# A two-layer streaming encoder step on one core: MLA heads of the 64-row tile merged, routing reordered, matmuls of the identity in three waits of TensorE

## The chip, the cores and the metric

The kernel runs on 1 core of one Trainium2 chip. The metric is the device time of one execution in microseconds; lower is better. The times before are those of three runs.

## What is computed

One inference step of two layers, in fp32, for 576 token rows: 512 rows of a prompt and 64 rows of a running sample whose 512 earlier rows lie in caches. Cut to its core:

```
layer 0: forgetting attention (8 heads) and stick-breaking attention (8 heads), one joint output projection
layer 1: multi-head latent attention (MLA, 16 heads): q, k and v projected from low-rank latents,
         a rotary part beside them, softmax under a block-causal mask
after each: x <- LayerNorm(alpha * x + sublayer(x))
channel mixer of both layers: 4 groups of 8 experts; the best group, then the best 2 experts in it;
         each expert is silu(x w_gate) * (x w_up) @ w_down, 1024 -> 256 -> 1024
outputs: the new x for prompt and sample, and the new cache rows
```

## The kernel before

The rows are held in five tiles: t = 0 to 3 of 128 prompt rows and t = 4 of the 64 sample rows. In the profiled execution the stages follow one another so: the attention of layer 0 (0 to 288 us), the output projection, norm and routing of layer 0 (`MixOut`, L1171, 289 to 392), its mixture of experts (`mixture`, L1684, 384 to 643), `combine` and the latents (L2002, to 745), MLA attention (745 to 972), `MixOut` of layer 1 (974 to 1062), its mixture (1062 to 1326) and the last combine (to 1367).

*Attention.* `attention` (L408) serves both layers; with `mla` it runs 8 pairs of heads. A pair is cut into `UNITS` = 10 units: unit u is head u%2 and tile u//2. On TensorE a pair runs through `turn(u)` (L673, transposes the probabilities of unit u), `values` (L684, at u = 3, 5, 7, 9), `scores(u + 4)` (L645, `LEAD` = 4) and those steps of the next pair's projections that `MLA_AFTER` (L394) puts behind u: {"q": -1, "q4": 0, "k": 2, "v": 4, "t4": 6, "t": 8}. On ScalarE the order behind u is `turn_out(u)` (L862, copies the transposed block out of PSUM), `exponent(u + 3)` (L854) and `copies(u)` (L784, the half of the projected step that ScalarE copies); on VectorE `logits(u + 3)` (L1006), `even(u + 2)` (L1029), `finish` (L1040, the attended rows) and its copies. The next turn waits for the `turn_out` of the one before it (`probsT_used`). A unit of the 64-row tile uses 64 partitions of two PSUM banks.

*Output projection and routing.* `MixOut` takes the tiles in the order 4, 0, 1, 2, 3 (`TURN`; numbers t of routing count in this order). The weights are split in a high and a low part, so a product is three matmuls (L210 to L212). Of each tile follow the norm, transposes (`turn_x`, L1300) and router logits (L1312). On VectorE `add_bias` and `choose` find the two experts of each row; `hot_done` releases `ranks(n)` on TensorE (L1324, L1327), which counts the rows ahead of each row for each expert; `seat(n)` (L1478 and the lines behind it) turns the counts to places and writes one-hot rows `hot_p` (128x64) and `hot_s` (128x32) of each tile and choice; `listed` releases `own_lists(n)` (L1335), and `row_lists` makes the lists of tokens from it. n = 0 stands for the first three tiles in turn, n = 1 for the last two. VectorE's order at the end is: choose(3), seat(0), add_bias(4), choose(4), seat(1).

*Weights.* An expert has 2 MB of gate and up weights and 1 MB of down weights. They stream through six slots each (`DEEP`). SP issues them in program order: two gate_up slots (`first`, `first + 1`) early in the out projection; when its last matmul is done (`y_ready` = 5) the further slots 0 to 4, gate_up and down in turn; when all logits are done (`logit_done` = 5) gate_up 5 and down 4 and 5 (L1238 to L1262, with L1133 and L1145 as the lines of the DMAs). From then on each load waits for its slot (`gu_used`, `dn_used`, L1771 to L1792). The second prefetch, from `y_ready` on, is four gate_up slots and six of down, 14 MB.

*Mixture.* GpSimd gathers 64 rows of each expert's list by an indirect DMA (L1816), TensorE transposes them (L1870), multiplies by gate and up (L1880) in two column groups, transposes the hidden rows, multiplies by down (L1897); GpSimd scatters the result (L1827). 30 experts are unrolled; a loop (L1847 to L1851) takes the last ones in trips of two, and there the column of indices is copied first (`column`, L1806). `combine` waits for all scatters.

Of the kernel before, what the change touches and what calls it, by code (L numbers as in the profile page):

```python
# [15 lines left out]
ALU = mybir.AluOpType  # L16
# [3 lines left out]
P = 128  # L20
# [193 lines left out]

def banks(k, first, count):

    return k.psum[:, first:first + count, :].rearrange("p b n -> p (b n)")
# [176 lines left out]
MLA_AFTER = {"q": -1, "q4": 0, "k": 2, "v": 4, "t4": 6, "t": 8}  # L394
# [13 lines left out]
def attention(k, mla, m, gates=None):  # L408
# [4 lines left out]
    PAIRS, SB_PAIRS = 8, 4  # L413
    tag = "mla" if mla else "ab"
    with ExitStack() as c:
# [45 lines left out]
        before_evened = 0 if mla else UNITS * SB_PAIRS  # L461
# [8 lines left out]
        def room_free(sem, p, u):  # L470
            return (sem, UNITS * p + u - 3 if u >= 4 else UNITS * p)
        bank_t, bank_o = banks(k, 4, 1), banks(k, 5, 1)
        proj = banks(k, 6, 2)
# [25 lines left out]
        values_at = range(3, UNITS, 2) if mla else range(2, UNITS, 2)  # L499
# [6 lines left out]
        def sync(sp):  # L506
# [12 lines left out]
            def load_past(p, par, fox):  # L519
# [5 lines left out]
                if fox:  # L525
                    fox_p = p - SB_PAIRS
                    if fox_p >= 2:
                        hold(sp, passed, (s["bias_ready"], UNITS * (fox_p - 1)))
                    for h in range(2):
                        sp.dma_start(cumk[par][h], k.cum_d[bass.ds(2 * fox_p + h, 1), :].to_broadcast([P, KEYS])).then_inc(s[f"cumk_in{par}"], 16)  # L530
# [56 lines left out]
        def tensor(pe, last_latent=None):  # L587
# [57 lines left out]
            def scores(p, par, u):  # L645
                h, t, rows, lo, width = unit_of(u)
                n = UNITS * p + u
# [6 lines left out]
                elif u >= LEAD:  # L654

                    used = u - 3 + (u % 2) if u >= UNITS - 2 else u - 4
                    hold(pe, passed, (s["scored"], n - u + used + 1), *([(s["kp_lo"], p + 1)] if u == UNITS - 2 and not mla else []))
                at_t = slice(t * P, t * P + rows)
                if mla:
# [13 lines left out]
            def turn(p, u, kind):  # L673
                _, t, rows, _, _ = unit_of(u)
                n = UNITS * p + u

                hold(pe, passed, (s["probs_ready"], n + 1) if kind == "sb" else (s["evened"], n + 1 - before_evened), (s["probsT_used"], n))
                for b in range(BLOCKS_OF[t]):
                    wide = NEW if b == 4 else P
                    last = nc.tensor.transpose(bank_t[0:wide, b * rows:(b + 1) * rows],  # L680
# [3 lines left out]
            def values(p, par, t):  # L684
# [6 lines left out]
                hold(pe, passed, (s["probsT_used"], UNITS * p + 2 * t + 2), (s["o_done"], n), *([(s[f"vp_in{par}"], of_parity(16, p, par))] if t == 4 and not mla else []))  # L691
# [7 lines left out]
            def pair(p, par, kind, more):  # L699
# [7 lines left out]
                for u in range(UNITS):  # L707
                    turn(p, u, kind)
                    if u in values_at:
                        values(p, par, u // 2 - 1)  # L710
                    if u + LEAD < UNITS:
# [65 lines left out]
        def scalar(act):  # L777
# [66 lines left out]
            def shares(p, u):  # L844

                _, t, rows, _, width = unit_of(u)
                n = UNITS * p + u
# [6 lines left out]
            def exponent(p, u):  # L854
                _, t, rows, _, width = unit_of(u)
                n = UNITS * p + u
# [5 lines left out]
            def turn_out(p, u):  # L862
                h, t, rows, _, _ = unit_of(u)
                n = UNITS * p + u
                hold(act, passed, (s["probsT_ready"], n + 1), (s["o_ready"], NT * p + t - 1 if t >= 2 else NT * p))
                full = min(BLOCKS_OF[t], 4)
                last = copy(probsT[:, t % 2, h, 0:full, 0:rows], bank_t[:, 0:full * rows].rearrange("p (b q) -> p b q", q=rows))
# [4 lines left out]
            def pair(p, par, kind, more):  # L872
# [11 lines left out]
                for u in range(UNITS):  # L884
                    turn_out(p, u)
                    beside(p, par, u, at, split, split_past, twice, keys)
                    if u + LEAD - 1 < UNITS:
# [29 lines left out]
        def vector(dve):  # L917
# [88 lines left out]
            def logits(p, u, kind):  # L1006

                _, t, rows, _, width = unit_of(u)
                n = UNITS * p + u

                hold(dve, passed, (s["scores_ready"], n + 1), *([(s["bias_ready"], n + 1 - UNITS * SB_PAIRS)] if kind == "fox" else []),
# [6 lines left out]
            def stick(p, u):  # L1018

                _, t, rows, _, width = unit_of(u)  # L1020
                n = UNITS * p + u
# [9 lines left out]
            def even(p, u):  # L1031

                _, t, rows, _, _ = unit_of(u)
                n = UNITS * p + u
# [11 lines left out]
            def pair(p, par, kind, more):  # L1046
# [14 lines left out]
                for u in range(UNITS):  # L1061
                    if kind == "sb":
                        if u + 2 < UNITS:
                            stick(p, u + 2)
                    else:
                        if u + LEAD - 1 < UNITS:
                            logits(p, u + LEAD - 1, kind)
                        if u + 2 < UNITS:
                            even(p, u + 2)
                    if u in values_at:  # L1070
                        finish(p, u // 2 - 1, kind)
# [12 lines left out]
        def gpsimd(pool):  # L1084
# [4 lines left out]
            def decay(p, par, u):  # L1089

                h, t, rows, lo, width = unit_of(u)
                n = UNITS * p + u
                fox_p = p - SB_PAIRS
                steps = Steps(pool, s["bias_step"], base=UNITS * fox_p + u, passed=passed)
                hold(pool, passed, *([(s[f"cumk_in{par}"], of_parity(32, fox_p, par)), (gates.tok_e, 4)] if u == 0 else []),
                     room_free(s["scored"], p, u), *([(s["dve_step"], UNITS * p)] if fox_p == 0 and u == 0 else []))
# [6 lines left out]
            def cut(p, u, room, src, fill, done):  # L1103

                _, t, rows, _, width = unit_of(u)
                hold(pool, passed, (s[src], UNITS * p + u + 1))
# [4 lines left out]
            def pair(p, par, kind, more):  # L1111
                if kind == "fox":
                    for u in range(UNITS):
                        decay(p, par, u)
                    return
                for u in range(UNITS):
# [54 lines left out]
class MixOut:  # L1171
# [7 lines left out]
    def __init__(self, k, c, tag, layer, r):  # L1179
# [27 lines left out]
        self.pad, self.blank, self.w_hi_done, self.w_lo_done = (sem(n) for n in "pad blank w_hi_done w_lo_done".split())  # L1207
        self.gmax_done, self.gap_done, self.gexp_done, self.egap_done, self.hot_done, self.ranked, self.listed, self.lists_done, self.tokens_ready = (
            sem(n) for n in "gmax_done gap_done gexp_done egap_done hot_done ranked listed lists_done tokens_ready".split())
# [5 lines left out]
        self.cum = banks(k, 1, 1)[:, 0:(NT + 1) * NE]  # L1215
# [22 lines left out]
    def sync(self, sp):  # L1238
# [1196 lines left out]
```

## Time and profile before

| | us |
|---|---|
| runs shown | 1367.59, 1376.92, 1373.27 |
| median of the runs | 1373.27 |
| the profiled execution | 1369.32 |
| its span | 1367.3 |

The mean granted clock of TensorE in the profiled execution is 0.931 of full speed. TensorE is busy for 84% of the span, VectorE for 50%, ScalarE for 31%, GpSimd for 18%.

How to read the rows: times are microseconds from the start of the span. In rows of a timeline the first number is the start, the second the length from the first start to the last end of the group, then engine, line, operation, output <- inputs, partitions x elements, and x with the number of instructions; in brackets the idle time of the engine before it and what ended that. PE is TensorE, DVE VectorE, ACT ScalarE, POOL GpSimd, SPq SyncE issuing a DMA. An f32 matmul call is two instructions.

### The profile page before, as it was taken

Reading aid. Unit: us, or ns where it says so; the run is one execution under the profiler, and the core shown is the slowest. Engines: PE = TensorE matmul, PEld = TensorE weight load, DVE = VectorE, ACT = ScalarE, POOL = GpSimd, SP = SyncE. Lnnn points to the kernel's source line nnn. Section 1 sums busy time; section 2 is a strip of 40 time slices with the busy share of each in tenths; the row PEclk is TensorE's granted clock in tenths of the full one; section 3 lists DMA queues with packets and bytes.
Section 4 is the critical chain, followed back from the end, with each engine's and each line's share of the span. In section 5 each row is a group of like instructions: output and inputs, shape, how many; then the busy total and the mean of one; then the engine's idle time right before and its main releaser. Section 6 shows DMA issues by size and latency. Waiting matters only on the chain. (4 is left out here: it accounts for less than half of the span.)

```text
span 1367.3 us, 23985 instructions
## 1 busy us (share of the span) xinstructions
PE 1152.9 (84%) x8036; PEld 802.2 (59%) x8036; DVE 687.6 (50%) x1867; ACT 425.0 (31%) x965; POOL 244.9 (18%) x367
## 2 busy tenths in 40 slices
PE   7999999889679988776696999999896799877860
PEld 5888899758545544343455667666586455434430
DVE  6777766675715421221643555555757254222227
ACT  5666666651112110111222444444511121111011
POOL 1222333311032222212100000000010322221123
PEclk9999999989679998999799999999997799999995
DMA  5222333362799999996702200000237999999965
GB/s 188 81 81 79 111 121 113 117 224 115 303 359 376 371 379 373 382 391 239 268 1 90 87 17 16 16 20 14 67 132 287 365 372 369 373 380 381 396 256 198
DMA packets 94686, 290.74 MB, mean 213 GB/s; under 512 B 13744, under 2 KB 24048, under 8 KB 94080
## 3 DMA queue, kind: packets, MB, share of 16 engines
q1 hardware_dynamic: 82720, 265.90, 53.3%
q0 software_dynamic: 10560, 18.90, 4.4%
q10 hardware_dynamic: 1312, 4.72, 0.9%
q8 instruction: 55, 0.90, 0.3%
q14 instruction: 39, 0.32, 0.1%
HBM read 275.91 MB, written 29.29 MB: 223 GB/s over the span
## 5 line engine op out<-in xcount | busy, mean ns | idle before, releaser
L1880 PE MATMUL psum<-w_gu,moe_xgT 128*64 128x256 f32 x1968 | 262.6, 411 | 68.5 <-DMA w_gu<-in_w_gate_up 52.3
L1880 PEld LDWEIGHTS psum<-w_gu,moe_xgT 128*64 128x64 f32 x1968 | 154.2, 146 | 159.5 <-issue 113.3
L1928 ACT ACTIVATE moe_silu<-psum 64x256 f32<-64x256 f32 x64 | 24.1, 377 | 335.5 <-PE psum L1880 294.3
L1953 DVE COPY moe_xgT<-psum 128x512 f32<-128x512 f32 x64 | 44.2, 691 | 163.7 <-PE psum L1870 162.9
L1827 POOL DMA_INDIRECT y_d<-mix,moe_slots x60 | 55.5, 925 | 360.2 <-DVE mix L1966 360.2
L210 PE MATMUL psum<-x_hi,ab_w_hi 128*128 128x288 f32 x384 | 115.5, 301 | 4.4 <-DVE ab_k_tok L978 3.3
L211 PE MATMUL psum<-x_lo,ab_w_hi 128*128 128x288 f32 x384 | 113.4, 295 | 0.0
L212 PE MATMUL psum<-x_hi,ab_w_lo 128*128 128x288 f32 x384 | 113.4, 295 | 0.0
L1961 DVE COPY moe_hidT<-psum 128x128 f32<-128x128 f32 x64 | 18.6, 291 | 141.4 <-PE psum L1888 139.9
L1897 PE MATMUL psum<-w_dn,moe_hidT 128*64 128x512 f32 x352 | 85.1, 604 | 2.2 <-issue 2.2
L1933 ACT ACTIVATE mix<-psum 64x512 f32<-64x512 f32 x64 | 37.7, 589 | 135.2 <-PE psum L1897 135.2
L210 PEld LDWEIGHTS psum<-x_hi,ab_w_hi 128*128 128x128 f32 x384 | 72.1, 188 | 7.5 <-issue 6.7
L211 PEld LDWEIGHTS psum<-x_lo,ab_w_hi 128*128 128x128 f32 x384 | 72.2, 188 | 0.3
L212 PEld LDWEIGHTS psum<-x_hi,ab_w_lo 128*128 128x128 f32 x384 | 72.1, 188 | 0.0
L1966 DVE COPY mix<-psum 64x512 f32<-64x512 f32 x64 | 44.4, 694 | 52.8 <-PE psum L1897 52.8
L859 ACT ACTIVATE mla_probs<-mla_score,mla_small 128x128 f32<-128x128 f32 (+4 forms) x80 | 48.2, 603 | 57.4 <-DVE mla_small L1014 56.4
L1816 POOL DMA_INDIRECT mix<-x_d,moe_tokens x54 | 51.0, 944 | 61.3 <-issue 61.3
L661 PE MATMUL psum<-mla_kh,mla_q 96*128 96x128 f32 (+4 forms) x160 | 59.6, 479 | 0.9 <-DVE mla_q L961 0.9
L1870 PEld LDWEIGHTS psum<-ident,mix 64*128 64x128 f32 x432 | 31.7, 141 | 38.2 <-issue 38.2
L1870 PE MATMUL psum<-ident,mix 64*128 64x64 f32 x432 | 39.1, 232 | 17.1 <-DMA mix<-x_d,moe_tokens 17.1
L2253 PE MATMUL psum<-mix,xT 128*128 128x512 f32 (+3 forms) x160 | 48.0, 459 | 3.4 <-ACT xT L2197 3.3
L211 PE MATMUL psum<-mix_w_lo,mix_mix_hi 128*128 128x512 f32 x128 | 49.8, 389 | 0.0
(334 smaller groups left out, 2220.0 us busy)
## 6 DMA issues: line engine op xcount, KB each, us to landing
w_gu<-in_w_gate_up SPq DMA_DIRECT2D x54, 2048.0 KB, 25.3
w_dn<-in_w_down SPq DMA_DIRECT2D x44, 1024.0 KB, 24.6
xT<-in_w_down SPq DMA_DIRECT2D x20, 1024.0 KB, 22.6
w_gu<-in_w_gate_up SPq DMA_DIRECT2D x10, 1536.0 KB, 20.5
combine_ys<-y_d SPq DMA_DIRECT2D x16, 512.0 KB, 7.1
xT<-in_w_gate_up SPq DMA_DIRECT2D x10, 512.0 KB, 22.7
xT<-cum_d SPq DMA_DIRECT2D x8, 544.0 KB, 6.3
w_q<-in_w_ab SPq DMA_DIRECT2D x8, 512.0 KB, 7.1
```

The source lines that it names most:

```text
L210: nc.tensor.matmul(dst, r32(ah), r32(bh), start=first, stop=False)
L211: nc.tensor.matmul(dst, r32(ah), r32(bl), start=False, stop=False)
L212: return nc.tensor.matmul(dst, r32(al), r32(bh), start=False, stop=last)
L661: last = nc.tensor.matmul(slot(u)[0:rows, 0:min(width, BANK)], q, key[:, 0:min(width, BANK)], start=True, stop=True)
L859: nc.scalar.activation(at_unit(probs, u)[0:rows], at_unit(score, u)[0:rows], ACT.Exp, scale=-1.0, bias=small[0:rows, u % NT, 0:1], accum_o ...
L1816: pool.indirect_dma_start(out=xg[n], out_offset=None, in_=k.x_d[:, :], in_offset=bass.IndirectOffsetOnAxis(ap=idx, axis=0), bounds_check=T ...
L1827: pool.indirect_dma_start(out=k.y_d[:, :], out_offset=bass.IndirectOffsetOnAxis(ap=idx, axis=0), in_=yo[n], in_offset=None, bounds_check=2 ...
L1870: last = nc.tensor.transpose(xtr(s)[:, j * CB:(j + 1) * CB], xg[n][:, j * P:(j + 1) * P], k.ident[side(n), side(n)])
L1880: last = nc.tensor.matmul(gu(s)[h * CB:(h + 1) * CB, 0:EH], xgT[:, s, j, :], gate_up_tile(k.w_gu[n], j)[:, h * EH:(h + 1) * EH], start=(j ...
L1897: last = nc.tensor.matmul(y(s)[h * CB:(h + 1) * CB, :], hidT[:, s, j, :], w_dn[n][:, j, h * BANK:(h + 1) * BANK], start=(j == 0), stop=(j ...
L1966: nc.vector.tensor_copy(yo[n][:, BANK:D], y(s)[CB:P, :]).then_inc(y_dve, 1)
L2253: last = nc.tensor.matmul(z(t)[0:ROWS[t], lo:hi], k.xT[:, j, t * P:t * P + ROWS[t]], k.w_latent[:, j, lo:hi], start=(j == 0), stop=(j == J ...
```

## The change

1. *MLA units.* With `mla` a pair has 9 units; the last (u = 8) holds both heads of the 64-row tile, one head on partitions 0 to 63, the other on 64 to 127. Its scores are four calls that alternate between the two column groups; its five transposes take 128 rows each, and the fifth goes to 128 free columns of bank 1. `MLA_AFTER` moves "k", "v", "t4" and "t" up by one unit; values of the tiles 0 to 3 stand at u = 3, 5, 7, 8.
2. *Prefetch.* A new semaphore `half_done` is raised when the first half (512 columns) of the last tile's out projection is done. SP issues two gate_up slots there; after `y_ready` = 5 the rest in a changed order: down 0, the third gate_up, down 1, 2, 3. The loads behind `logit_done` stay.
3. *Routing.* VectorE's order becomes choose(3), add_bias(4), choose(4), seat(0), seat(1). The counts of the two `ranks` get PSUM banks of their own. The twelve one-hot operations of the first three tiles go from `seat(0)` on VectorE to GpSimd, released by `seated`.
4. *stay_busy.* TensorE multiplies 512 columns of a repeated identity by the identity, into a bank that nobody reads: 12 times at the start of combine 0, 4 times between logits(4) and ranks(1), 7 times behind own_lists(1); the latter two in both layers.
5. *Last indices.* In the scatter loop the copies of the indices are issued ahead of the waits for the results.

```diff
+def stay_busy(k, times):
+    for _ in range(times):
+        k.nc.tensor.matmul(k.psum[:, 7, :].rearrange("p (a n) -> p a n", a=4), k.ident[:], k.ident[:].unsqueeze(1).to_broadcast([P, 4, P]), start=True, stop=True)
...
-MLA_AFTER = {"q": -1, "q4": 0, "k": 2, "v": 4, "t4": 6, "t": 8}
+MLA_AFTER = {"q": -1, "q4": 0, "k": 1, "v": 3, "t4": 5, "t": 7}
...
+    units = UNITS - 1 if mla else UNITS
+    both_heads = lambda u: mla and u == units - 1
...
+                if both_heads(u):
+                    for a, b in ((0, BANK), (BANK, width)):
+                        for h in range(2):
+                            last = nc.tensor.matmul(slot(u)[h * NEW:(h + 1) * NEW, a:b], qh[par][h][0:QW, SEQ:T], kh[par][h][0:QW, lo + a:lo + b],
+                                                    start=True, stop=True)
...
+                    turned = bank_t[0:wide, b * rows:(b + 1) * rows] if b * rows < BANK else turned_new[0:wide, :]
...
+                if both_heads(u):
+                    for b, src in enumerate((bank_t[:, :], turned_new)):
+                        keys_at, rows_at, n_b = (slice(0, P), slice(0, 4), 4) if b == 0 else (slice(0, NEW), slice(4, 5), 1)
+                        last = copy(probsT[keys_at, t % 2, :, rows_at, 0:NEW], src[keys_at, :].rearrange("p (b h q) -> p h b q", b=n_b, h=2))
...
+        rest = [n for n in range(DEEP - 1) if n not in (first, first + 1)]
+        sp.wait_ge(self.half_done, 1)
+        prefetch_gate_up(k, sp, layer, [rest[0], rest[2]])
+
         sp.wait_ge(self.y_ready, NT)
-        rest = [n for n in range(DEEP - 1) if n not in (first, first + 1)]
-        if layer == 0:
-            prefetch_gate_up(k, sp, layer, rest[0:1])
-            rest = rest[1:]
-        for n in range(3):
-            prefetch_down(k, sp, layer, [n])
-            prefetch_gate_up(k, sp, layer, rest[n:n + 1])
-        prefetch_down(k, sp, layer, [3])
+        prefetch_down(k, sp, layer, [0])
+        prefetch_gate_up(k, sp, layer, [rest[1]])
+        prefetch_down(k, sp, layer, [1, 2, 3])
...
+                if i == NT - 1 and n == J - 1:
+                    done.then_inc(self.half_done, 1)
...
         logits(NT - 1)
+        stay_busy(k, 4)
         ranks(1)
         own_lists(0)
         own_lists(1)
+        stay_busy(k, 7)
...
         choose([NT - 2], False)
-        seat(0)
         add_bias(NT - 1)
         choose([NT - 1], True)
+        seat(0)
         seat(1)
...
+        pool.wait_ge(self.seated, 1)
+        for t in range(*ROUTED[0]):
+            for c_ in range(2):
+                pool.tensor_scalar(self.hot_p[:, c_, t, :], k.iota[:, 0:CB], self.place[:, c_, t:t + 1], None, ALU.is_equal)
+                last = pool.tensor_scalar(self.hot_s[:, c_, t, :], k.iota[:, 0:NE], self.e_of[:, c_, t:t + 1], self.held[:, c_, t:t + 1],
+                                          ALU.is_equal, ALU.mult)
+        last.then_inc(self.listed, 1)
...
+                    if copied is None:
+                        idx = column(r["slots"], y_idx, yi_done, b, s)
+                    else:
+                        idx = y_idx[s][:, 0:1]
                     hold(pool, passed, (y_act, b + 1), (y_dve, b + 1))
-                    idx = column(r["slots"], y_idx, yi_done, b, s)
...
+                    for s in range(TRIP):
+                        column(r["slots"], y_idx, yi_done, TRIP * i + FIRST + s, s)
                     for s in range(TRIP):
                         scatter(TRIP * i + FIRST + s, s, i, TRIP * i + s + 1)
...
+        stay_busy(k, 12)
         turn_x(0)
         for t in range(NT):
             down(t)
```

## Rows read from the trace of the kernel before

**Rows 1.** The page, the chain that ended last, shares of the span by line.
```profile
SPq L1145 7%; SPq L1133 5%; PE psum L1880 2%; DMA w_gu<-in_w_gate_up 2%; PE psum L210 1%; PE psum L212 1%; PE psum L211 1%; PE psum L1897 1%; PE psum L1274 1%; DVE early_x L2077 0%; DMA mix<-x_d,moe_tokens 0%; DVE early_x L2075 0%; PE psum L1312 0%; DVE early_x L2088 0%; PE psum L1870 0%
```

**Rows 2.** Windows: stretch, length, engines' busy us, TensorE's clock, DMA share, GB/s.
```profile
1113.00:1290.00 177.00, 149.08 (x1090) 81.82 (x1086) 54.44 (x135) 20.94 (x44) 38.68 (x42) 0.95 1.03 377
1030.00:1035.00 5.00, 5.00 (x26) 4.17 (x25) 3.16 (x29) 0.00 (x0) 0.00 (x0) 1.00 0.00 0
345.00:350.00 5.00, 5.00 (x26) 4.17 (x25) 3.15 (x29) 0.00 (x0) 0.00 (x0) 1.00 0.00 0
1060.00:1065.00 5.00, 0.12 (x2) 0.00 (x0) 0.84 (x6) 0.00 (x0) 2.39 (x3) 0.50 1.02 408
```

**Rows 3.** Timeline of SP, layer 1: first issue of the second prefetch, first refill.
```profile
1034.66 0.37 SPq L1145 DMA_DIRECT2D w_dn<-in_w_down  x1
...
1075.86 0.37 SPq L1133 DMA_DIRECT2D w_gu<-in_w_gate_up  x1
```

**Rows 4.** Source line L1145 from 1030 to 1062: last issues, and time to landing.
```profile
L1145 SPq DMA_DIRECT2D xT<-in_w_down x2: 543/2431/4319, 1055.7 to 1056.3; - x2
...
DMA to landing us min/median/max: 4.9/22.3/25.1
```

**Rows 5.** Timeline of PE, layer 1: out projection, routing, first block, a late block.
```profile
1026.17 0.48 PE L210 MATMUL psum<-mix_w_hi,mix_mix_hi 128*128 128x512 f32 x1
...
1043.51 3.63 PE L1312 MATMUL psum<-mix_small,xT 128*128 128x36 f32 x16 [0.78 <-DVE xT L1512]
...
1053.09 0.74 PE L1324 MATMUL psum<-moe_hidT,tri 128*128 128x96 f32 x2 [5.95 <-DVE moe_hidT L1456]
...
1068.39 1.09 PE L1870 MATMUL psum<-ident,mix 64*128 64x64 f32 x8 [8.26 <-DMA mix<-x_d,moe_tokens]
1070.40 5.42 PE L1880 MATMUL psum<-w_gu,moe_xgT 128*64 128x256 f32 x32 [0.93 <-issue]
...
1285.12 1.95 PE L1880 MATMUL psum<-w_gu,moe_xgT 128*64 128x256 f32 x16
```

**Rows 6.** Timeline of DVE, layer 1: add_bias(4), start of seat(1).
```profile
1050.33 0.15 DVE L1422 TENSOR_TENSOR glog<-psum,mix_small 128x4 f32<-128x4 f32 x1
...
1055.97 0.25 DVE L1478 SCALAR_TENSOR_TENSOR moe_xg<-iota,mix_e_of,psum 128x32 f32<-128x32 f32 x1 [2.45 <-PE psum L1327]
```

**Rows 7.** Timeline of POOL, layer 1: first gather; the last trip's index and scatter.
```profile
1062.00 1.06 POOL L1816 DMA_INDIRECT mix<-x_d,moe_tokens  x1 [22.68 <-issue]
...
1326.55 0.18 POOL L1806 COPY moe_y_idx<-moe_slots 64x1 int32 x1 [1.24 <-DVE mix L1966]
1327.61 0.93 POOL L1827 DMA_INDIRECT y_d<-mix,moe_y_idx  x1 [0.88 <-POOL moe_y_idx L1806]
```

**Rows 8.** Groups of POOL by form: count, busy us, mean ns, idle before.
```profile
L1566 POOL TENSOR_TENSOR mix_mv<-mix_mv,half 128x1 f32<-128x1 f32 x8 | 12.2, 1526 | 83.5 <-DVE mix_mv L1557 83.5
L1097 POOL TENSOR_SCALAR ab_bias<-xT,cum_tok 128x128 f32<-128x128 f32 x8 | 4.4, 553 | 31.2 <-DVE ab_small L1014 29.5 <-DVE ab_score L1025 1.7
```

**Rows 9.** Timeline of PE in MLA: a middle pair, and the last one.
```profile
874.58 3.60 PE L616 MATMUL psum<-mla_ckvT,mla_wkv 128*128 128x512 f32 x8
878.01 0.38 PE L680 MATMUL psum<-ident,mla_probs 128*128 128x128 f32 x2
...
879.68 0.52 PE L680 MATMUL psum<-ident,mla_probs 128*128 128x128 f32 x3
...
885.83 1.02 PE L661 MATMUL psum<-mla_kh,mla_q 96*64 96x512 f32 x2
...
966.29 0.60 PE L680 MATMUL psum<-ident,mla_probs 128*128 128x128 f32 x4 [1.06 <-issue]
...
968.95 0.48 PE L680 MATMUL psum<-ident,mla_probs 64*128 64x64 f32 x5 [0.73 <-issue]
```

**Rows 10.** Timeline of ACT in the same middle pair of MLA.
```profile
878.30 1.02 ACT L782 ACTIVATE mla_kh<-psum 64x1024 f32<-64x1024 f32 x1 [0.53 <-PE psum L616]
879.22 0.37 ACT L782 ACTIVATE mla_probsT<-psum 128x256 f32<-128x256 f32 x1
```

**Rows 11.** Timeline of PE at the start of combine 0.
```profile
658.18 1.97 PE L2241 MATMUL psum<-ident,early_x 128*128 128x128 f32 x8 [15.16 <-DVE early_x L2088]
```

More of the change, by code:

```diff
@@ L413, in attention, with unit @@
     PAIRS, SB_PAIRS = 8, 4
+    units = UNITS - 1 if mla else UNITS
+    both_heads = lambda u: mla and u == units - 1
+    def unit(u):
+        h, t, rows, lo, width = unit_of(u)
+        return h, t, P if both_heads(u) else rows, lo, width
     tag = "mla" if mla else "ab"
@@ L645, in scores @@
             def scores(p, par, u):
-                h, t, rows, lo, width = unit_of(u)
-                n = UNITS * p + u
+                h, t, rows, lo, width = unit(u)
+                n = units * p + u
                 if u == 0:
@@ L706, in pair @@
                 projections(-1)
-                for u in range(UNITS):
+                for u in range(units):
                     turn(p, u, kind)
                     if u in values_at:
-                        values(p, par, u // 2 - 1)
-                    if u + LEAD < UNITS:
+                        values(p, par, values_at[u])
+                    if u + LEAD < units:
                         scores(p, par, u + LEAD)
@@ L844, in shares @@
             def shares(p, u):
-                _, t, rows, _, width = unit_of(u)
-                n = UNITS * p + u
+                _, t, rows, _, width = unit(u)
+                n = units * p + u
                 z = slot(u)[0:rows, 0:width]
@@ L854, in exponent @@
             def exponent(p, u):
-                _, t, rows, _, width = unit_of(u)
-                n = UNITS * p + u
+                _, t, rows, _, width = unit(u)
+                n = units * p + u
                 hold(act, passed, (s["scored"], n + 1), room_free(s["probsT_ready"], p, u))
@@ L1018, in stick @@
             def stick(p, u):
-                _, t, rows, _, width = unit_of(u)
-                n = UNITS * p + u
+                _, t, rows, _, width = unit(u)
+                n = units * p + u
                 left = at_unit(score, u)[0:rows]
@@ L1031, in even @@
             def even(p, u):
-                _, t, rows, _, _ = unit_of(u)
-                n = UNITS * p + u
+                _, t, rows, _, _ = unit(u)
+                n = units * p + u
                 steps = Steps(dve, s["dve_step"], base=n, passed=passed)
@@ L1484, in seat @@
             steps.then(v.tensor_scalar(part(flag), part(place), float(CB), -float(CB), ALU.is_ge, ALU.mult))
-            steps.then(v.tensor_tensor(part(place), part(place), part(flag), ALU.add))
+            moved = v.tensor_tensor(part(place), part(place), part(flag), ALU.add)
+            if n == 0:
+                moved.then_inc(self.seated, 1)
+                return
+            steps.then(moved)
             for t in tiles:
```

84 lines of the change are left out of this document (44 added, 40 removed).

## The prediction

> **What bounds the kernel now.** I read the chain that ended last first: its two largest lines are SP's issues of expert weights, L1145 with 7% and L1133 with 5% of the span, and no compute line has more than 2% [rows 1]. So the two MoE stages hang on the stream of weights. The busy time by windows says the same: from 1113 to 1290 the DMA engines are full (share 1.03, 377 GB/s), though TensorE is busy for 149 of the 177 us [rows 2]. A full pipe ends earlier only if it starts earlier and never runs dry. It starts late: in 1030 to 1035, and in layer 0 in 345 to 350, the share is 0.00 while TensorE is wholly busy with the out projection [rows 2]. SP issues the first of the 14 MB of the second prefetch at 1034.66 [rows 3], the last at 1056.3, and this one needs 22 to 25 us to land [rows 4], so the prefetched weights are all there at about 1080. The first slot is free again, and the next weights are issued, at 1075.86 [rows 3], when the first block's up product ends (1070.40 + 5.42) [rows 5]. These two times, 1075.86 and 1080, decide: the pipe stays full as long as the first is not the later one. Call the first X.
>
> The stages outside (attention, MLA, combine) are bound by TensorE or by its handshakes, and what they gain or lose counts in full.
>
> **The prefetch (two slots at half_done).** Groups of three matmuls run from 1026.17 [rows 5] to just before SP's 1034.66 [rows 3], twelve of them, 0.7 us each. The half that raises half_done ends with the fourth, at 1029.0. SP waits on nothing else there, so its first issue comes 5.65 us earlier. Total bytes are the same, so the prefetch ends at 1080 - 5.65 = 1074.4. If X keeps up, the layer ends 5.65 us earlier. Layer 0 has the same empty window [rows 2], so I count it twice: -11.3. Lowest gain 0 (X doesn't keep up), highest 11.3. Two slots in a row at the front instead of one gate_up and one down change no landing that the first block waits for: gate_up 0 has landed before.
>
> **Does X keep up? Routing reordered, fillers, GpSimd.** logits(4) end at 1043.51 + 3.63 = 1047.14 on TensorE [rows 5], but DVE, busy with seat(0), adds their bias only at 1050.33 [rows 6]. With seat(0) behind choose(4), add_bias(4) goes at 1047.2, 3.1 us earlier; the hot rows that ranks(1) needs, 2.76 us after it before (1050.33 [rows 6] to 1053.09 [rows 5]), come at 1049.9. Now four fillers are queued ahead of ranks(1). The price of one is two f32 instructions of 512 columns: eight of them run from 874.58 to 878.01 [rows 9], 0.43 each, so 0.86 at the clock granted there and twice that, 1.71, at half of it, which is the level (0.50, 1.2 GHz) of 1060 to 1065 [rows 2]. They end between 1050.6 and 1054.0; I take 1052.9, most of them at the low level, because TensorE starts them low. ranks(1) takes 1053.09 [rows 5] to 1055.97, where DVE, which waited for it, goes on [rows 6], about 2.8 us at the low level; at 2.4 GHz half, so it ends at 1054.3, 1.6 earlier. seat(1) follows, then own_lists(1) (0.5 cheaper at the high level) and row_lists. From seat(1) to the first gather it was 1055.97 [rows 6] to 1062.00 [rows 7], 6.0 us; now 1054.4 + 5.5, so the gather goes at about 1060.0, 2.0 earlier (bounds 0.5 to 2.5 by the two ends of the fillers). From gather to the first block's transposes 6.39 us stay (1062.00 [rows 7] to 1068.39 [rows 5]): 1066.4. The seven fillers, from about 1058, take 6.0 or 12.0 us, ending 1064 to 1070; I take 1065.5, inside the wait for the gather. They buy the clock for the first block: 1068.39 to 1075.82 was 7.43 us, in which 32 up matmuls took 5.42; sixteen at the high level take 1.95 [rows 5], 32 take 3.9. With the transposes shorter too: 5.4 us. X = 1066.4 + 5.4 = 1071.8. From an issue to the first byte I allow 1.5 us, an estimate (at 1034.66 something was issued, at 1035 nothing had moved [rows 2, 3]); 1073.3 is before 1074.4, by 1.1 us. The pipe stays full, the margin is thin.
>
> The twelve hot operations on GpSimd have cover only if they end before DVE has seat(1) ready. seat(0) without them follows choose(4) (1050.6) and ends at about 1052.4; own_lists(0) is needed by 1056.8. So 4.4 us for twelve, 0.37 each. No row shows GpSimd doing this shape: its tensor_scalar of 128x128 takes 0.55 us, its power of one column 1.53 [rows 8]. Of 128x64 and 128x32, a half and a quarter of the former's size, I take 0.35, hidden; the ends are 0.21 (0.55 by size alone, 0.28 and 0.14) and 1.53. At 0.55 the lists come 2.2 us late and the pipe is dry for 1.1.
>
> The Trainium skill has a rule that speaks against this part ("SBUF — State Buffer", section "SBUF: two separate sides"): DVE and GpSimd share one port pair under an exclusive lock, and the loser stands for the whole instruction. By it GpSimd's operations would stretch by part of seat(1), some 2 us, of which the margin takes 1.1, and the sum would be -10.3 where the durations of the rows alone give -12.1. No row shows both at work here.
>
> **MLA: the two heads of the 64-row tile as one unit.** In a pair, the scores of this tile are two units of about 1.1 us each: 1.02 for two instructions of 512 columns [rows 9], plus the 64 rest columns. Two column groups overlap: sixteen 256-column instructions in two groups run in 1.95 us [rows 5], 0.12 each, where one group pays half of 0.43; that is 57%. So 2.19 becomes 1.25, -0.94. Transposes: five of 64 rows twice (0.48 [rows 9] each) become five of 128 rows, -0.15. Against this, the projections move up by one unit and the places beside them change. First, ACT's k copy (878.30, 1.02) stands ahead of turn_out, 0.37 [rows 10], and the next turn starts at 879.68, 1.67 after k's end at 878.01 [rows 9]. Before, a turn, values and a score filled it; with k after u=1 there are a turn and a score but no values, 1.1 to 1.2 us, so TensorE stalls about 0.5. Second, nothing stands between turn 6 and turn 7 now (the t4 step is behind 5). The last pair, which has no projections, shows this gap: 1.06 idle ahead of the turn at 966.29 [rows 9]; I take 0.95. Per pair -1.09 + 0.5 + 0.95 = +0.36, seven pairs: +2.5. The last pair has one turn cycle fewer (0.73 idle and 0.48 [rows 9]): -1.2. Sum +1.3. Bounds: no stall at all gives 7 x -1.09 - 2.1 = -9.7; both stalls doubled +11.5. I take the middle because both stalls have rows of their own.
>
> **Indices early.** The scatter of the loop waits behind a copy that begins only when DVE's output is there: copy at 1326.55, scatter at 1327.61 [rows 7]. With the copies ahead of that wait the scatter goes at 1326.6: -1.06 at the end of each layer's last trip, where the combine waits for it. -2.1 (bounds 0 and -2.1).
>
> **Twelve fillers at combine 0.** They need 10.3 us, or 20.6 at the low level; TensorE idles 15.16 us there [rows 11]. Hidden at the high level; at the low one up to 5.4 late. Gain at most 1.0, if the transposes' 1.97 us [rows 11] halve; I take 0, as ACT's and DVE's steps set the tile after.
>
> **Sum.** -11.3 + 1.3 - 2.1 = -12.1. The profiled execution took 1369.32 us (span 1367.3), 0.29% under the median of the runs, 1373.27; 0.9% either way. From the median: 1361.2, rounded to 1361.
>
> **Rivals.**
> A. The MLA stalls are covered by other work (one chain on ACT and DVE per pair fewer): MLA -9.7. For it: ACT and DVE each lose a unit; against: the 1.06 gap is there in the last pair. -23.1: 1350.
> B. Routing wins nothing: the fillers cost what they buy, X stays 1075.8. Then the pipe is dry for 1075.8 + 1.5 - 1074.4 = 2.9 us a layer, and -12.1 + 5.8 = -6.3: 1367.
> C. The change doesn't do what it says: the fillers never bring the clock up. Four end at 1054.0, seven take 12 us, and the first block stays slow: X = 1078.4, dry for 5.5 a layer, -1.1: 1372. For it: all of 1060 to 1065 at 0.50 [rows 2]; against: matmul stretches elsewhere are granted 1.00 [rows 2].
> D. Slower: GpSimd's hot operations cost what its one-column power costs, 1.53 [rows 8]. Twelve take 18.4 us and end at 1070.8, 14.0 late; X = 1085.8, dry for 12.9 a layer, -12.1 + 25.8 = +13.7: 1387. It decides from 0.97 us an operation, where 12 x (0.97 - 0.37) = 7.2 eats the margin of 1.1 and the 6.05 a layer of gain. Against: a power is a dearer function than a compare, and 128x128 took 0.55.
>
> **How the numbers follow.** Forecast 0.45, A 0.20, B 0.17, C 0.11, D 0.07. A change of 1% (13.7 us) is about what a measurement of this kernel can tell from none: under 1359.5 is faster, over 1387.0 slower. All of A and two fifths of the forecast's own spread (1357 to 1365) are faster, 0.20 + 0.18, and 0.02 of B: 0.40. Of D a good half is slower, with a little for the low end of the twelve fillers: 0.05. The rest, 0.55, is the same. The range runs from A to just beyond C: 1350 to 1373; it leaves out the lower half of A, D and the edge of C.
>
> **What would show it.** Right: SP's first L1133 some 5.6 us before the out projection's last matmul; DMA share near 1 from there through X; the twelve GpSimd operations under 0.37 us and done before seat(1); ranks(1) and the first block at a granted clock near 1; in MLA a pair of 0.3 to 0.4 us more, with idle ahead of turn 7 and of the turn behind k; the last scatter right after its DVE copy. Wrong: a hole in the DMA share near X (B to D); a period shorter by about 1 us in MLA (A); a long GpSimd stretch ahead of own_lists(0) (D).

## The result, and the profile after

The changed kernel took 1359.6 us (median of four runs, 1357.35 to 1361.46), the kernel before 1372.22 in the runs beside it. The ratio is 0.9912, with a 95% interval of 0.9884 to 0.9940: 12 us faster, between 8 and 16. The forecast was 1361. Its sum of -12.1 was met, but by three terms that were all off (by +5.6, -4.6 and +1.4 us) and nearly cancelled, so a good part of the agreement is luck. The profiles show that first, the experiments then measure it.

The two profiled executions differ by less than the medians: spans of 1367.3 and 1359.6. A part of one stage explains this (below).

*The refill, layer 1.* SP's timeline, the windows around the refill (columns as in [rows 2]) and TensorE's timeline of the changed kernel:

```profile
1026.11 1.61 SPq L1158 DMA_DIRECT2D w_gu<-in_w_gate_up  x2
1031.55 0.37 SPq L1170 DMA_DIRECT2D w_dn<-in_w_down  x1
...
1069.65 6.05 SPq L1158 DMA_DIRECT2D w_gu<-in_w_gate_up  x2
```

```profile
1060.00:1065.00 5.00, 4.72 (x18) 2.10 (x16) 0.00 (x0) 0.00 (x0) 4.05 (x5) 1.00 1.05 366
1069.00:1072.00 3.00, 2.06 (x22) 1.44 (x20) 1.11 (x2) 0.38 (x1) 0.00 (x0) 1.00 0.59 112
1105.00:1282.00 177.00, 147.72 (x1088) 81.89 (x1088) 54.66 (x146) 20.44 (x43) 40.11 (x43) 0.95 1.03 376
```

```profile
1040.40 3.63 PE L1339 MATMUL psum<-mix_small,xT 128*128 128x36 f32 x16 [0.78 <-DVE xT L1545]
1043.83 6.40 PE L218 MATMUL psum<-ident 128*128 128x512 f32 x8
1050.07 0.36 PE L1351 MATMUL psum<-moe_hidT,tri 128*128 128x96 f32 x2
...
1054.69 1.46 PE L1362 MATMUL psum<-moe_xgT 64*64 64x32 f32 x20 [3.20 <-POOL moe_xgT L1569]
1056.08 7.97 PE L218 MATMUL psum<-ident 128*128 128x512 f32 x14
1064.33 0.69 PE L1915 MATMUL psum<-ident,mix 64*128 64x64 f32 x8 [0.28 <-DMA mix<-x_d,moe_tokens]
1065.94 3.67 PE L1925 MATMUL psum<-w_gu,moe_xgT 128*64 128x256 f32 x32 [0.93 <-issue]
```

Read from the first fence: the first two prefetched slots are issued 5.4 us ahead of the issue that follows the out projection's end, where 5.65 was forecast. The refill starts 38.1 us behind that issue (1069.65 - 1031.55); before it was 41.2 [rows 3]. From the second: in 1060 to 1065 the granted clock is 1.00 where it was 0.50 [rows 2], so the fillers do what they say, and the up product of the first block takes 3.67 us where it took 5.42 [rows 5]. But in 1069 to 1072 the DMA share is 0.59 with 112 GB/s. There is the hole that the forecast had ruled out by 1.1 us. Before, there was none: the mean share from 1036 to 1080 was 1.02. In the late windows the stream is what it was, 376 GB/s.

*GpSimd's new work.* The first two and the last two of the twelve one-hot operations in GpSimd's timeline, and VectorE's start of seat(1):

```profile
1049.24 0.45 POOL L1568 TENSOR_SCALAR moe_xgT<-iota,mix_place 128x64 f32<-128x64 f32 x1 [13.04 <-DVE mix_place L1514]
1049.69 0.46 POOL L1569 TENSOR_SCALAR moe_xgT<-iota,mix_e_of,mix_held 128x32 f32<-128x32 f32 x1
...
1053.67 0.46 POOL L1568 TENSOR_SCALAR moe_xgT<-iota,mix_place 128x64 f32<-128x64 f32 x1
1054.09 0.55 POOL L1569 TENSOR_SCALAR moe_xgT<-iota,mix_e_of,mix_held 128x32 f32<-128x32 f32 x1
```

```profile
1051.53 0.25 DVE L1507 SCALAR_TENSOR_TENSOR moe_xg<-iota,mix_e_of,psum 128x32 f32<-128x32 f32 x1 [2.39 <-PE psum L1354]
```

The twelve take 5.4 us, 0.45 each and not 0.35, and own_lists starts when the last is done (the 3.20 us of waiting at 1054.69 end with GpSimd). VectorE meanwhile waited 2.39 us for ranks(1), which stood behind the four fillers; its seat(1) ended at 1054.78, so the two engines were done at nearly the same time.

*MLA.* TensorE's timeline in a middle pair:

```profile
877.95 0.41 PE L699 MATMUL psum<-ident,mla_probs 128*128 128x128 f32 x2 [0.43 <-issue]
...
883.61 1.19 PE L675 MATMUL psum<-mla_kh,mla_q 96*64 96x512 f32 x8
884.74 0.55 PE L699 MATMUL psum<-ident,mla_probs 128*128 128x128 f32 x3
...
888.02 0.63 PE L699 MATMUL psum<-ident,mla_probs 128*128 128x128 f32 x4 [0.89 <-ACT mla_probsT L801]
...
890.30 0.71 PE L699 MATMUL psum<-ident,mla_probs 128*128 128x128 f32 x5
```

Both stalls are where they were forecast, 0.43 and 0.89 us; the merged scores take 1.13 from start to next start (883.61 to 884.74), 1.06 less than the two units before (1.12 and 1.07).

*Indices.* GpSimd's last scatter:

```profile
1320.52 0.93 POOL L1870 DMA_INDIRECT y_d<-mix,moe_y_idx  x1 [2.30 <-DVE mix L2011]
```

VectorE's copy ended at 1319.55, so the scatter starts 0.97 us after it. Before it was 1.30: that copy ended at 1326.31, the scatter stands in [rows 7]. The gain is 0.33, not 1.06.

The stages of several profiles, as differences of times in their timelines (us). "Refill" and "result" run from the first down-weight issue behind the out projection to the first refill and to the end of VectorE's last result copy of that layer; "between" from layer 0's last scatter to the first MLA scores; "MLA" from there to the out projection.

| kernel | result 0 | between | MLA | refill 1 | result 1 |
|---|---|---|---|---|---|
| before | 293.8 | 100.2 | 228.6 | 41.2 | 291.7 |
| after | 291.0 | 104.5 | 225.3 | 38.1 | 288.0 |
| after, again (a1) | 288.5 | 107.0 | 225.3 | 38.1 | 288.2 |
| MLA only (a2) | 289.5 | 101.4 | 226.1 | 42.3 | 293.0 |
| prefetch only (a3) | 290.5 | 104.9 | 228.5 | 40.8 | 292.2 |
| no prefetch (a4) | 290.7 | 104.8 | 225.3 | 38.2 | 292.0 |
| no twelve fillers (b1) | 289.1 | 106.7 | 225.2 | 38.2 | 289.1 |
| no fillers (b2) | 290.8 | 105.0 | 225.2 | 42.5 | 294.4 |
| one-hot on VectorE (b3) | 288.2 | 106.1 | 226.4 | 37.3 | 288.2 |
| MLA steps 2, 4, 6, 7 (b4) | 291.3 | 100.1 | 221.6 | 39.3 | 289.5 |
| MLA steps 2, 4, 6, 8 (c1) | 291.0 | 100.0 | 225.8 | 39.3 | 290.1 |
| shared one-hot (c2) | 289.5 | 106.6 | 225.8 | 39.3 | 289.4 |
| both (c3) | 288.9 | 106.9 | 222.2 | 39.2 | 289.4 |
| one-hot on VectorE, 2, 4, 6, 7 (c4) | 291.0 | 100.5 | 221.5 | 38.1 | 288.4 |

Among the kernels with the early prefetch, result 1 follows the refill: 288.0 to 289.1 with a refill at 37.3 to 38.2, 289.4 to 290.1 at 39.2 to 39.3, 292.2 at 40.8, 294.4 at 42.5.

### The profile page after: what moved, and what is told of

It is laid out like the page before. It is cut to its first block and busy times, and to the rows that moved or that the text cites. A ratio compares the mean times of both kernels' runs of the same rounds, so it can differ in the third digit from the quotient of the medians.

```text
span 1359.6 us, 23901 instructions
## 1 busy us (share of the span) xinstructions
PE 1171.8 (86%) x8064; PEld 807.1 (59%) x8064; DVE 672.6 (49%) x1811; ACT 417.8 (31%) x933; POOL 255.7 (19%) x391
## 3 DMA queue, kind: packets, MB, share of 16 engines
q10 hardware_dynamic: 1312, 4.72, 0.9%
## 5 line engine op out<-in xcount | busy, mean ns | idle before, releaser
L1925 PE MATMUL psum<-w_gu,moe_xgT 128*64 128x256 f32 x1968 | 255.6, 403 | 71.4 <-DMA w_gu<-in_w_gate_up 52.1
L1925 PEld LDWEIGHTS psum<-w_gu,moe_xgT 128*64 128x64 f32 x1968 | 151.4, 143 | 159.3 <-issue 114.1
L878 ACT ACTIVATE mla_probs<-mla_score,mla_small 128x128 f32<-128x128 f32 (+4 forms) x72 | 42.0, 584 | 54.1 <-DVE mla_small L1039 53.8
L1069 DVE COPY mix<-psum 128x128 f32 (+3 forms) x80 | 21.8, 273 | 57.3 <-PE psum L714 57.3
L629 PE MATMUL psum<-mla_wq,mla_cqT 128*128 128x192 f32 (+1 forms) x240 | 44.6, 341 | 6.4 <-DVE mla_kh L2175 3.6
```

Of the source, the lines that this page charges most:

```text
L629: group = lambda dst, pairs: [nc.tensor.matmul(dst, a, b, start=(n == 0), stop=(n == len(pairs) - 1)) for n, (a, b) in enumerate(pairs)][-1]
L1925: last = nc.tensor.matmul(gu(s)[h * CB:(h + 1) * CB, 0:EH], xgT[:, s, j, :], gate_up_tile(k.w_gu[n], j)[:, h * EH:(h + 1) * EH], start=(j ...
```

## The experiments

**a1: the changed kernel again.** No edit.

> The changed kernel itself, a second profile of it. In its first profile the first projections of MLA ran at a low granted clock and the stretch from the last scatter of layer 0 to the first MLA scores took 104.5 us, 4.3 more than in the profile of the kernel before (100.2). Theory 'chance': the low clock there comes and goes, this profile shows about 100 us and a span about 4 us shorter than 1359.6. Theory 'fillers': the twelve fillers ahead bring it about, and it is there again, 104 us. Time: ratio near 0.991 by both.

Measured 0.9912 (0.9886 to 0.9937), 1361.8 us. The low clock was there again, 107.0 us. Alone this spoke for the fillers; b1, b2, b4 and c4 decide.

**a2: MLA alone.** The kernel before with the MLA edits of the change and nothing else.

> The kernel before with the MLA part alone. The prediction's theory: both stalls cost more than the merge saves, +0.36 us a pair, MLA 1.3 us longer. Theory from the two traces (pairs 29.59 before, 29.42 after; the stage from its first scores to the out projection 228.6 and 225.3): 0.17 us a pair less and one or two us less at the last pair, -2.5 to -3.5 us in all, a ratio of 0.998.

Measured 0.9975 (0.9957 to 0.9994), -3.4 us by the ratio; MLA 226.1, in this profile 2.5 us less than before. The prediction's +1.3 falls, the reading of the traces stands.

**a3: the early prefetch alone.**

```diff
+        sp.wait_ge(self.half_done, 1)
+        prefetch_gate_up(k, sp, layer, [rest[0], rest[2]])
...
         sp.wait_ge(self.y_ready, NT)
+        prefetch_down(k, sp, layer, [0])
+        prefetch_gate_up(k, sp, layer, [rest[1]])
+        prefetch_down(k, sp, layer, [1, 2, 3])
```

> The kernel before with the early prefetch alone, routing and fillers as they were. The refill's start stays 41 us behind the out projection's end, and the prefetched weights are all there 38 to 40 us behind it. Theory 'the pipe runs dry': some 2.5 to 4.5 us of DMA hole a layer at the first refill, so 1 to 3 us a layer are left of 5.65, -2 to -6 us, ratio 0.996 to 0.998. Rival 'the refill doesn't matter, what counts is the start': the whole -11.3, ratio 0.992, with no hole.

Measured 0.9986 (0.9965 to 1.0007), -1.9 us, not told from no change. The windows of a3 show the dry pipe:

```profile
1072.00:1078.00 6.00, 5.23 (x40) 3.36 (x36) 0.62 (x1) 0.38 (x1) 0.97 (x2) 0.81 0.33 73
```

In these 6 us the share is 0.33, a hole of 4.0 us. Over windows of 1 us from 1062 to 1088 the missing share adds to 4.7 us; in the kernel before it is none. Of 5.4 us of earlier start less than one is left. The rival with the whole -11.3 falls.

**a4: the change without the early prefetch.** SP's order as before, all else as after.

> The changed kernel with the prefetch in its old places and order. Theory 'the pipe': the earlier first block starts no weight earlier than the queue lets it, so routing and fillers alone win nothing in the MoE stages; only MLA (-3) and indices (-0.7) are left: -4 us, ratio 0.997. Rival 'the first block's earlier end counts by itself': 3 us a layer more, -10, ratio 0.993.

Measured 0.9961 (0.9944 to 0.9979), -5.3 us by the ratio. The refill starts at 38.2 us as in the changed kernel, but result 1 comes at 292.0, as before. An earlier first block alone brings nothing in the MoE stage. The expected -4 lies in the interval, the rival's -10 doesn't. So a3 and a4 are each worth little in the MoE stages, and only together the 4 us of layer 1. The times agree: alone the two make -1.9 and -5.3 of the whole change's -12, and the rest, some 5 us, comes only with both (each figure is good to 2 to 4 us).

**b1: without the twelve fillers.**

```diff
-        stay_busy(k, 12)
```

> The changed kernel without the twelve fillers of combine 0. From the last scatter of layer 0 to the first MLA scores took 100.2, 101.4 and 104.9 us in profiles without them, 104.5, 104.8 and 107.0 with them. Theory 'fillers cost': the activity ahead makes the granted clock fall later in that stage; without them 100 to 102 us, 3 to 5 us faster than the changed kernel. Theory 'chance': the low clock falls where it will, 101 to 105 us and no difference in time. The prediction's theory (hidden, 0) is the second one.

Measured 0.9921 (0.9894 to 0.9947), 1362.0 us, level with a1's 1361.8. "Between" took 106.7, so the low clock there is not brought about by the fillers. It comes and goes: 100 to 101 us in before, a2, b4, c1, c4 and 104 to 107 in the others, with fillers and without. The windows of 704 to 740 show the difference, here of c4 and then of b1:

```profile
704.00:740.00 36.00, 27.41 (x135) 18.45 (x133) 11.41 (x46) 7.17 (x17) 1.38 (x2) 0.95 0.07 19
```

```profile
704.00:740.00 36.00, 28.34 (x102) 18.13 (x101) 9.47 (x37) 4.65 (x10) 0.68 (x1) 0.76 0.07 19
```

The granted clock was 0.95 in one and 0.76 in the other. What decides it stays open. It accounts for the two first profiles lying closer together than the medians: the changed kernel's profile had 4.3 us more there.

**b2: without any filler.** All three calls left out.

> The changed kernel without any filler. Theory 'clock': the first block runs at the low clock again, 7.4 us instead of 5.2, and the refill starts 40 to 41 us behind the out projection instead of 38.1; the DMA hole grows by the same 2 to 3 us a layer, so 4 to 5 us are lost in the two MoE stages. Rival 'fillers stand in the way': four fillers end 3.2 us after ranks(1) could begin, without them the lists come earlier and make up for the clock: refill at 38 us, no difference.

Measured 0.9959 (0.9937 to 0.9982), 1366.4 us, some 4.5 slower than b1 and a1; the intervals of the ratios overlap a little. Theory "clock" stands:

```profile
1066.81 1.09 PE L1913 MATMUL psum<-ident,mix 64*128 64x64 f32 x8 [8.30 <-DMA mix<-x_d,moe_tokens]
1068.83 6.46 PE L1923 MATMUL psum<-w_gu,moe_xgT 128*64 128x256 f32 x32 [0.93 <-issue]
```

The up product takes 6.46 us instead of 3.67, the refill starts at 42.5, later than the expected 40 to 41, and result 1 comes 6.2 to 6.4 us later than in the two profiles of the changed kernel. Result 0 (290.8 against 291.0 and 288.5) lies within its scatter, so a loss in layer 0 is not shown. "In the way" falls: the lists came no sooner, since GpSimd's operations ended as late as ever.

**b3: the one-hot operations back on VectorE**, in seat(0) in its new place.

> The changed kernel with the twelve one-hot operations back on VectorE, in the new order. On GpSimd they took 5.4 us (0.45 each) and ended at 1054.6, on VectorE seat(1) ended at 1054.8; VectorE waited 2.4 us for ranks(1) behind the fillers. Theory 'they are level': on VectorE they take 2.2 us of that wait, seat(1) begins at the same time, lists come at most 0.2 us sooner or later: refill at 38 us, no difference in time. Rival (the prediction's): the move frees VectorE, so undoing it makes the lists 2 us later and the refill starts at 40 us; 4 us slower.

Measured 0.9890 (0.9843 to 0.9937), 1358.1 us. Theory "level" was nearly right; the refill even starts 0.8 sooner, at 37.3:

```profile
1053.19 0.36 PE L1351 MATMUL psum<-moe_hidT,tri 128*128 128x96 f32 x2
1053.39 1.23 PE L1354 MATMUL psum<-moe_hidT,ones 128*128 128x96 f32 x10
1054.65 1.00 PE L1362 MATMUL psum<-moe_xgT 64*64 64x32 f32 x12
1057.75 0.65 PE L1362 MATMUL psum<-moe_xgT 128*64 128x32 f32 x8 [2.10 <-DVE moe_xgT L1519]
```

own_lists(0) (x12) is now done while VectorE works on seat(1), and only own_lists(1) (x8, 0.65) is left behind it. In the changed kernel all twenty ran there, 1.46, and that is where the 0.8 us come from. The move to GpSimd bought nothing; result 1 is the same.

**b4: projections behind units 2, 4, 6, 7.**

```diff
-MLA_AFTER = {"q": -1, "q4": 0, "k": 1, "v": 3, "t4": 5, "t": 7}
+MLA_AFTER = {"q": -1, "q4": 0, "k": 2, "v": 4, "t4": 6, "t": 7}
```

> The changed kernel with the projections behind units k: 2, v: 4, t4: 6, t: 7 instead of 1, 3, 5, 7. Theory 'places': k moved up to 1 is what leaves TensorE 0.43 us idle, and the t4 step moved away is what leaves the gap of 0.89 us between the turns 6 and 7. With k back at 2 the first stall goes and with t4 at 6 most of the second: a pair of 28.2 to 28.6 us instead of 29.42, MLA 6 to 8 us shorter, ratio to before about 0.986. Rival: the chain of ScalarE and VectorE sets the pair, the idle time turns up elsewhere, 29.4 us as now.

Measured 0.9888 (0.9844 to 0.9932), 1355.9 us; MLA 221.6, a pair 28.9. Half of the expected gain: the stall behind k is gone, the gap before turn 7 shrinks to 0.45, but 0.29 appears ahead of turn 6, where the t4 step stood in the changed kernel. So the rival holds for a part.

```profile
880.01 0.63 PE L699 MATMUL psum<-ident,mla_probs 128*128 128x128 f32 x4 [0.29 <-issue]
...
881.91 0.63 PE L699 MATMUL psum<-ident,mla_probs 128*128 128x128 f32 x4 [0.45 <-issue]
...
1047.59 2.47 PE L1362 MATMUL psum<-moe_xgT 64*64 64x32 f32 x20 [4.40 <-POOL moe_xgT L1569]
```

The refill came at 39.3 here and in c1, though the routing is that of the changed kernel. The last row shows why: the fillers ahead of ranks(1) took 5.24 us instead of 6.40, TensorE then waited 4.40 us for GpSimd instead of 3.20, the granted clock was 0.50 from 1047.5 to 1050.1, and own_lists took 2.47 us instead of 1.46. In c1 it was 4.72 us of waiting, 0.50 and 2.48 us.

**c1: projections behind units 2, 4, 6, 8**, the old numbers.

> The changed kernel with the projections behind the old units 2, 4, 6, 8 (8 is now the last unit). Theory 'places': with k and t4 where they were, both stalls shrink as with t at 7; t at 8 fills the 0.69 us before the last values, but its copies come late for the next pair's first scores, which wait for them: a pair of 28.5 to 29.2 us, within 0.3 of the version with t at 7 (28.9), MLA 221 to 224 us. Rival (the prediction's reason for a loss): the merge itself brings the stalls, wherever the projections stand: 29.4 us as in the changed kernel, 225 us.

Measured 0.9923 (0.9903 to 0.9943), 1360.6 us; MLA 225.8, pairs of 29.6. Neither theory had the size. The stalls are those of b4 (0.30 and 0.45), but t at 8 costs a little more than they save: the next pair's first scores wait for its copies, and the projection behind them for its weights.

```profile
889.41 1.55 PE L679 MATMUL psum<-mla_kh,mla_q 96*128 96x128 f32 x8 [0.21 <-DVE mla_q L986]
891.65 4.14 PE L629 MATMUL psum<-mla_wq,mla_cqT 128*128 128x192 f32 x24 [0.69 <-DMA mla_wq<-in_w_uq]
```

**c2: one-hot operations shared**, eight on GpSimd and four on VectorE; two fillers ahead of ranks(1), two behind.

```diff
-        stay_busy(k, 4)
+        stay_busy(k, 2)
         ranks(1)
+        stay_busy(k, 2)
```

> The changed kernel with the one-hot operations shared: GpSimd takes eight (first two tiles), VectorE four (third tile); two fillers ahead of ranks(1) and two behind it instead of four ahead. Theory: GpSimd's twelve operations and the four fillers both end at the same time, so neither alone pays, both together do: the lists come 1.5 to 2 us sooner, the refill starts 36.0 to 36.8 us behind the out projection instead of 38.1, the DMA hole of 1.4 us closes, 1 to 1.5 us a layer, ratio 0.990. Rival: the port pair that GpSimd and VectorE share makes the operations side by side slower than 0.45 and 0.25 us, refill at 38 us as now.

Measured 0.9920 (0.9893 to 0.9948), 1362.7 us: no gain, and the refill starts later, at 39.3. Neither theory is right. The operations ran at 0.45 us on the mean beside VectorE, and seat(1) took 3.08 us where it takes 3.04 without GpSimd's work, so the rival's slowing is too small to matter; and the gather did go 1.7 us sooner against the out projection's end; but the seven fillers now ended 2.18 us before the gather landed, and the clock fell:

```profile
1057.47 6.28 PE L218 MATMUL psum<-ident 128*128 128x512 f32 x14
1065.92 1.09 PE L1920 MATMUL psum<-ident,mix 64*128 64x64 f32 x8 [2.18 <-DMA mix<-x_d,moe_tokens]
1067.93 5.99 PE L1930 MATMUL psum<-w_gu,moe_xgT 128*64 128x256 f32 x32 [0.93 <-issue]
```

```profile
1062.00:1066.00 4.00, 1.82 (x6) 0.55 (x5) 0.00 (x0) 0.00 (x0) 3.30 (x4) 0.98 1.04 368
1066.00:1072.00 6.00, 5.08 (x28) 3.45 (x30) 0.69 (x1) 0.00 (x0) 2.33 (x3) 0.50 1.04 281
```

The granted clock is 0.98 up to 1066 and 0.50 behind it, just for the first block, whose up product takes 5.99 instead of 3.67. The seven fillers ran at the high clock and took 6.28 us instead of 7.97: faster fillers end sooner, and their number was right for the slower ones only.

**c3: c2 with the projections of b4.**

> Shared one-hot operations, two and two fillers, and the projections of MLA behind units 2, 4, 6, 7. Theory: the two gains add: MLA 221.6, refill at 36 to 37, about 6 us faster than the changed kernel, ratio to before 0.986 to 0.988. Rival: what the refill gains is given back, as the prefetched weights are not there earlier: only MLA's 3.7 us, 0.989.

Measured 0.9891 (0.9872 to 0.9909), 1358.1 us. MLA 222.2, the refill at 39.2 as in c2. The rival's figure, but for another reason than the rival's: c2's part brought no earlier refill.

**c4: b3 with the projections of b4.**

> All one-hot operations on VectorE, four fillers ahead of ranks(1), projections of MLA behind units 2, 4, 6, 7. Theory: refill at 37.3 as with this placing before (0.8 sooner than the changed kernel), MLA 221.6: 4 to 5 us faster than the changed kernel, ratio to before about 0.988, 1 us behind the shared version. Rival: GpSimd's part doesn't matter to the time, level with the shared version within 0.5 us.

Measured 0.9870 (0.9852 to 0.9889), 1354.9 us, the fastest median of all and below both kernels: some 5 to 7 us under the changed kernel. MLA took 221.5, so 3.8 us of it are the projections'. The refill started at 38.1, not at 37.3: own_lists(1) took 1.06 us instead of b3's 0.65, the seven fillers 8.90 instead of 7.97, and the first block's transposes followed them without a gap. What the rest of the gain is, no run shows; in this profile "between" had the high clock (100.5). Against the changed kernel the intervals of the two ratios overlap by a hair (0.9889 and 0.9884).

## Why the forecast came out as it did

The total came out near, and none of the three terms that made it had its size. As measured in the traces they add up to -5.7 - 3.3 - 0.7 = -9.7, inside the interval of the result (-8 to -16) like the forecast's -12.1; the runs can't tell the two sums apart, the stages can. Some 2 us of the median's 12 are thus put down to no stage.

*Prefetch and routing: forecast -11.3, measured -5.7.* The start came 5.4 us earlier, close to the 5.65 worked out. X, the refill, came 38.1 us behind the out projection where 37.1 was forecast. That is 1.0 late: the gather went 1.1 late, most of it because GpSimd's operations cost 0.45 and not 0.35 (the limit that the prediction gave for hiding them was 0.37), so that all of own_lists ran behind seat(1), 1.46 us. The move back in b3 gives 0.8 of it back; ranks(1) and seat(1), 0.2 each, are the rest. The step that failed most is the other time of the comparison: "the prefetched weights are all there at about 1080", which made 1074.4 with the change. It was taken from an issue's time plus its time to landing, but before the change the last prefetched transfers still shared the pipe with the first refills, issued at 1075.86, and so landed late, the last one at 1081.3, 46.7 us behind the out projection. In a3, with the same late refill but the early start, it landed at 38.7: 8.0 earlier for a start 5.4 earlier. In the changed kernel, too, the queue behind them is empty: the last ones, issued at 1046.4 to 1046.9, land 18.9 to 23.3 us later, at 1070.2 at the latest, and the share falls from 1069 on: 37.5 to 38.6 us behind the out projection, not the 39.7 of the forecast. The margin of +1.1 was in truth negative, with a hole of 1.6 us in layer 1 (missing share in windows of 1 us from 1062 to 1084; before, none). 5.4 - 1.6 = 3.8; result 1 comes 3.8 us sooner than the mean of the kernels with only one of the two parts or neither (288.0 and 288.2 with b1 and b3, mean 288.4, against 292.2 for before, a2, a3, a4). The same account holds for a3: 5.4 - 4.7 = 0.7, and its result 1 is that of the kernels without the early start. In layer 0 result 0 scatters from 288 to 294 with nothing changed (293.8 and 289.5 for before and a2, which are the same there); the means of the same groups differ by 1.9, which makes 5.7 with layer 1's 3.8, but with this scatter the 1.9 is not told from none. The mechanism (a pipe that must not run dry; both parts needed) is what a3 and a4 show; the hole of 1.6 lies between the forecast's none and the 2.9 of rival B, whose cause, a late X, was the smaller half of it.

*MLA: forecast +1.3, measured -3.25 by the traces and -3.4 alone.* Both stalls were placed rightly and sized well: 0.5 and 0.95 forecast, 0.43 and 0.89 measured. The step that failed is the saving, which was sized too small: scores -1.06 for -0.94, transposes -0.23 for -0.15 (0.42 and 0.45 before, 0.64 now). These four sum to +0.03 a pair. Measured were -0.17 in the middle pairs (29.59 to 29.42) and -0.26 on the mean of all seven, where +0.36 was forecast; the rest, some 0.2, sits in spacings of steps that no single row carries. The last pair: -1.4 for -1.2. A net of small differences was multiplied by seven.

*Indices: forecast -2.1, measured -0.65.* The step that failed is "the scatter goes at 1326.6". It took the whole time from index copy to scatter as the copy's price. But a scatter without a copy ahead starts as late: in the kernel before, scatters of the unrolled blocks start 0.85 us after VectorE's copy (copy to 1306.51, scatter at 1307.36). Only 0.33 of the 1.06 was the copy's.

*Twelve fillers: forecast 0, and no difference within the intervals* (b1 against a1). They end at 649.7, 4.3 us ahead of the transposes, which take 1.97 as before. The granted clock had fallen again by then (0.50 in 654 to 656).

*Rivals.* A (MLA's stalls covered) didn't hold in the change; b4 shows that most of it (-7.0 of the -9.7) was to be had by placing. C (fillers without effect) falls by 1060 to 1065 at 1.00 and by b2, where their absence costs 4.5 us. D falls: 0.45 is far from 0.97. The prediction's rule of the Trainium skill ("SBUF — State Buffer", "SBUF: two separate sides"), by which the loser stands for the whole instruction, is there for VectorE's operations in a two-port mode or with two SBUF inputs; which of seat(1)'s are such, no row shows. The trace shows much less than the 2 us that the prediction worked out from it. While VectorE stood idle, GpSimd's operations started every 0.44 us, and beside seat(1) every 0.46; the last of them took up to 0.55, and seat(1) took 3.26 us instead of the 3.04 that it takes in the kernel before and in b3, where GpSimd does nothing beside it. So the two slowed each other by some 0.1 and 0.2 us; eight compares of VectorE ran in 1.6 us beside GpSimd's.

## What to carry to other kernels

Starting a stream earlier pays only as far as its consumer frees the first slot before the early data is used up. So work out both times, and don't take the end of a prefetch from a landing time that later transfers have stretched. The bytes and the rate of the pipe are another way, if all that uses the pipe is counted: in the changed kernel 371 GB/s over the 43 us from 1026 to 1069 are 16 MB, more than the prefetch's 14 MB. Before costing an instruction that is moved off a path, look for the same successor without it elsewhere in the trace: the distance that is left is not its price. Ahead of the first block, fillers that ended 0.3 us before it held its clock and fillers that ended 2.2 us before it did not; whatever shortens or stretches the wait, or speeds the fillers up, calls for a new count.

## What the runs showed of the hardware

- A gap of 2.2 us in front of the first block was followed by a granted clock of 0.50 for it (c2), a gap of 0.28 us (after) by 1.00. The length of the gap alone does not decide: ahead of own_lists one of 3.20 us (after) was followed by 1.00, one of 4.40 us (b4) by 0.50.
- GpSimd's compare took 0.43 to 0.45 us for 128x64 and 0.46 to 0.47 for 128x32, where a second operation (a multiplication) goes with it, while VectorE stood idle; another TENSOR_SCALAR of 128x128 took 0.55 [rows 8]. VectorE's and GpSimd's compares ran side by side and were slowed by 0.1 to 0.2 us in all.
- An indirect DMA of GpSimd started 0.85 to 0.97 us after its releaser, with its indices long ready.
- The same projections between layer 0's last scatter and the first MLA scores took 100 to 107 us from one profile to the next, by the clock granted in 704 to 740 (0.95 to 0.76), whatever the kernel; why is open.
